# The last norm of a two-block transformer kernel, moved to tokens on the partitions

## The edit

The features' tiles of h and of the feed-forward output are brought to tokens on the partitions while the down projection runs. After each of the first four groups TensorE transposes one block of 128 tokens of h (eight transposes), and ScalarE copies the result into o_tok, which now holds all 512 tokens. ScalarE multiplies each evicted tile of ff by its gains in place; after the fifth group TensorE transposes the first four tiles (16 transposes), and ScalarE copies them to f_tok after the sixth. The last four tiles are transposed behind the last group and stay in PSUM. The mean is taken by four products with one column of 1/1024 each, so that it lands with tokens on the partitions, and the root works on 128 x 4 values. One scalar_tensor_tensor on each of eight pieces of 128 x 512 then scales and adds. The group loop on TensorE is written out in place of a loop of two passes.

```diff
--- before.py
+++ after.py
@@ -256,13 +256,19 @@
     def ffn_area(n, at):
         a = Area(at, end)
         hidden = a.take(f"hidh{n}", [P, FT, L], F32R), a.take(f"hidl{n}", [P, FT, L], F32R)
+        pre_at = a.at
         pre = a.take(f"pre{n}", [P, 2, L + 2])
         t1 = a.take(f"t1{n}", [P, 2, L])
         t2 = a.take(f"t2{n}", [P, L])
         b = Area(x_at, x_end)
-        return hidden, pre, t1, t2, b.take(f"ff{n}", [P, KT, L]) if n == 2 else None
+        if n < 2:
+            return hidden, pre, t1, t2, None
+        tok = b.take("o_tok", [P, NFULL, D]), place("f_tok", [P, NFULL, SEQ], F32, pre_at)[0]
+        return hidden, pre, t1, t2, (b.take("ff", [P, KT, SEQ]), *tok)
 
     ffn = [ffn_area(n, arena) for n in range(3)]
+    ff, o_tok, f_tok = ffn[2][4]
+    r_col = small[:, 54:58]
 
     a = Area(arena, end)
     yr = a.take("yr", [P, KT, L])
@@ -297,9 +303,6 @@
     m_t = post_t
     mh, ml = xh, xl
     mix = yr
-    a = Area(arena, end)
-    o_tok = a.take("o_tok", [P, 2, D])
-
     ps = ctx.enter_context(nc.psum_tensor("ps", [P, 8, 512], F32))
     flat = ps[:, :, :].rearrange("p b n -> p (b n)")
     scratch = nc.dram_tensor("c_scratch", (FOX_H, L), F32, kind="Internal").ap()
@@ -638,9 +641,8 @@
         down(PH_DOWN2, dram["w_ffn_out_2"][0])
         for c in range(NFULL):
             sp.wait_ge(s("o_tok_ready"), 2 * (c + 1))
-            sp.dma_start(out[0, P * c:P * (c + 1), :], o_tok[:, c % 2, :]).then_inc(s(f"stored{c % 2}"), 16)
-        for c in range(2):
-            sp.wait_ge(s(f"stored{c}"), 16 * NFULL // 2)
+            sp.dma_start(out[0, P * c:P * (c + 1), :], o_tok[:, c, :]).then_inc(s("stored"), 16)
+        sp.wait_ge(s("stored"), 16 * NFULL)
 
 
     def causal_pv(out_main, out_tail, vt, pt, width):
@@ -1003,18 +1005,37 @@
         dense(PH_SBOUT, oh, ol, ("sb_o_done", 1))
         dense(PH_OUT, mh, ml, ("m_ready", 0))
         pe_sum(pe, 5, META)
-        feed_forward(2, PH_UP2, PH_DOWN2, 5, 6)
-        pe_sum(pe, 7, META)
-        for c in range(NFULL):
-            for g in range(2):
-                b = 2 * c + g
-                pe.wait_ge(s("out_ready"), KT)
-                if b >= 4:
-                    pe.wait_ge(s("o_tok_ready"), b - 3)
-                for m in range(4):
-                    last = nc.tensor.transpose(ps[:, 4 + b % 4, P * m:P * (m + 1)],
-                                               h[:, 4 * g + m, META + P * c:META + P * (c + 1)], ident)
-                last.then_inc(s("out_t"), 1)
+        dense(PH_UP2, xh, xl, ("x_ready", KT * 5), 6, META)
+
+        def turned_out(src, c, g, bank):
+            for m in range(4):
+                last = nc.tensor.transpose(ps[:, bank, P * m:P * (m + 1)], src(4 * g + m)[:, P * c:P * (c + 1)], ident)
+            return last
+
+        for m in range(KT):
+            pe_group(pe, PH_DOWN2, m // 4, m % 4, *ffn[2][0], ("hid_ready", FT * 2) if m == 0 else None)
+            if m < 4:
+                for g in range(2):
+                    if m >= 2:
+                        pe.wait_ge(s("h_kept"), 2 * m + g - 3)
+                    turned_out(lambda k: h[:, k, META:L], m, g, 4 + (2 * m + g) % 4).then_inc(s("h_turned"), 1)
+            elif m == 4:
+                pe.wait_ge(s("h_kept"), KT)
+                pe.wait_ge(s("ff_ready"), 4)
+                for c in range(NFULL):
+                    turned_out(lambda k: ff[:, k, :], c, 0, 4 + c).then_inc(s("ff_turned"), 1)
+        pe.wait_ge(s("ff_kept"), NFULL)
+        for m in range(4, KT):
+            pe.wait_ge(s("ff_ready"), m + 1)
+            for c in range(NFULL):
+                last = nc.tensor.transpose(ps[:, 4 + c, P * (m - 4):P * (m - 3)], ff[:, m, P * c:P * (c + 1)], ident)
+            if m == KT - 1:
+                pe.wait_ge(s("sq_used"), KT * 8 + 2)
+                for c in range(NFULL):
+                    mean = nc.tensor.matmul(ps[:, 1, c:c + 1], ssq[:, META + P * c:META + P * (c + 1)], mean_d[:, 0:1],
+                                            start=True, stop=True)
+                mean.then_inc(s("ssum"), 1)
+        last.then_inc(s("ff_turned"), 1)
 
 
     @block.scalar
@@ -1404,13 +1425,26 @@
         for m in range(KT):
             act_x(act, 6, m, m, ROW_FFNPRE, ("h_post", m + 1), META)
         up(2, PH_UP2, 6)
-        for i in range(2):
-            for mm in range(4):
-                for n in range(3):
-                    split_ahead(act, act_hi, PH_DOWN2, i, 3 * mm + n, i == 1)
-                act.wait_ge(s("psum_free"), evacuated(PH_DOWN2, i, mm))
-                act_square(act, 7, 4 * i + mm, mm, ffn[2][4][:, 4 * i + mm, :], META)
-        act_rstd(act, 7, META)
+        for m in range(KT):
+            i, mm = m // 4, m % 4
+            for n in range(3):
+                split_ahead(act, act_hi, PH_DOWN2, i, 3 * mm + n, i == 1)
+            if m < 4:
+                for g in range(2):
+                    act.wait_ge(s("h_turned"), 2 * m + g + 1)
+                    copy(o_tok[:, m, SEQ * g:SEQ * (g + 1)], ps[:, 4 + (2 * m + g) % 4, :]).then_inc(s("h_kept"), 1)
+            if m == KT - 1:
+                tables_for(act, "ln_exp")
+            act.wait_ge(s("psum_free"), evacuated(PH_DOWN2, i, mm))
+            act.wait_ge(s("sq_used"), KT * 7 + 1 + m)
+            nc.scalar.activation(sq[:, mm % 2, META:L], ff[:, m, :], ACT.Square).then_inc(s("sq_ready"), 1)
+            copy(ff[:, m, :], ff[:, m, :], scale=gains[:, ROW_FFNPOST + m:ROW_FFNPOST + m + 1]).then_inc(s("ff_ready"), 1)
+            if m == 5:
+                for c in range(NFULL):
+                    act.wait_ge(s("ff_turned"), c + 1)
+                    copy(f_tok[:, c, :], ps[:, 4 + c, :]).then_inc(s("ff_kept"), 1)
+        act.wait_ge(s("ssum"), 8)
+        act_rsqrt(act, ps[:, 1, 0:NFULL], r_col, r_col, eps, "rstd_ln", 7).then_inc(s("rstd_ready"), 1)
 
 
     @block.gpsimd
@@ -1967,21 +2001,21 @@
                 V.tensor_copy(mix[:, 4 * i + uj, META:L], out_of(PH_OUT, uj)).then_inc(s("psum_free"), 1)
         post_norm(dve, mix, ROW_MIXPOST, 5, 0, "h_post", 5, ROW_FFNPRE)
         up(2, PH_UP2, 6)
-        ff = ffn[2][4]
         for i in range(2):
             for mm in range(4):
                 for n in range(3):
                     split_ahead(dve, dve_lo, PH_DOWN2, i, 3 * mm + n, i == 1)
                 dve.wait_ge(s("mm_done"), group_end(PH_DOWN2, i, mm))
-                V.tensor_copy(ff[:, 4 * i + mm, META:L], out_of(PH_DOWN2, mm)).then_inc(s("psum_free"), 1)
-        post_norm(dve, ff, ROW_FFNPOST, 7, KT, "out_ready", None, None)
+                V.tensor_copy(ff[:, 4 * i + mm, :], out_of(PH_DOWN2, mm)).then_inc(s("psum_free"), 1)
+        dve.wait_ge(s("rstd_ready"), 8)
+        dve.wait_ge(s("h_kept"), KT)
+        dve.wait_ge(s("ff_kept"), NFULL)
+        dve.wait_ge(s("ff_turned"), NFULL + 1)
         for c in range(NFULL):
             for g in range(2):
-                b = 2 * c + g
-                dve.wait_ge(s("out_t"), b + 1)
-                if c >= 2:
-                    dve.wait_ge(s(f"stored{c % 2}"), 16)
-                V.tensor_copy(o_tok[:, c % 2, 512 * g:512 * (g + 1)], ps[:, 4 + b % 4, :]).then_inc(s("o_tok_ready"), 1)
+                o = o_tok[:, c, SEQ * g:SEQ * (g + 1)]
+                V.scalar_tensor_tensor(o, ps[:, 4 + c, :] if g else f_tok[:, c, :], r_col[:, c:c + 1], o, ALU.mult, ALU.add)\
+                    .then_inc(s("o_tok_ready"), 1)
 
 
 _INS = ["x", "meta_tokens", "fox_norm", "fox_w_in", "fox_b_f", "fox_q_gain", "fox_k_gain", "fox_w_out", "hgrn_norm",
```

## What the kernel has to compute

```python
def rmsnorm(x, g):
    xf = x.astype(jnp.float32)
    y = xf * lax.rsqrt(jnp.mean(xf * xf, axis=-1, keepdims=True) + NORM_EPS)
    return (y * g.astype(jnp.float32)).astype(x.dtype)

def swiglu(hn, w_ffn_in, w_ffn_out):
    a, b = jnp.split(hn @ w_ffn_in, 2, axis=-1)
    return (jax.nn.silu(a) * b) @ w_ffn_out

def second_block(...):
    ...
        ff = swiglu(rmsnorm(h, norm_ffn_pre[l]), w_ffn_in[l], w_ffn_out[l])
        h = h + rmsnorm(ff, norm_ffn_post[l])
    return h[:, N_META:]
```

## Baseline

| | before |
|---|---|
| median of 3 runs | 3085.65 us (3085.4 to 3087.3) |
| profiled execution | 3086.73 us, span 3085.0 us |
| PE busy | 2937.2 us (95%) |
| DVE, ACT, POOL busy | 1475.1 us (48%), 1080.7 us (35%), 207.5 us (7%) |
| behind the last group: scaling (L506), eight | 745 ns each |
| behind the last group: adding to h (L509), eight | 692 ns each |
| behind the last group: transposes (L1015), 32 | 5.9 us |
| behind the last group: copies out of PSUM (L1984), eight | 689 ns each |
| stores of the output, four of 512 KB | 2.6 us from issue to landing |

### One profiled run, no edit

The page is one execution under the profiler, slowest core; times in us unless marked ns, Lnnn a source line. Parts: engine busy times, 40 slices in busy tenths (PEclk is TensorE's granted clock), DMA queues, the critical chain, the costliest instruction groups (busy, mean ns, idle before and its releaser), DMA issues.

```text
span 3085.0 us, 46426 instructions
## 1 busy us (share of the span) xinstructions
PE 2937.2 (95%) x17893; PEld 2546.3 (83%) x17893; DVE 1475.1 (48%) x2064; ACT 1080.7 (35%) x1697; POOL 207.5 (7%) x169
## 2 busy tenths in 40 slices
PE   8999999999999867799999999999999999799997
PEld 7877779999999856699988887887788887588885
DVE  5545545554344566555553443653533335544423
ACT  4333324333233433343332232232444444332221
POOL 1000000000000122210001110010000000200000
PEclk9999989999999977799999999999999999899998
DMA  4222213332333200033333323322211112233331
GB/s 124 54 60 52 56 45 93 88 88 85 93 121 92 57 1 0 7 91 94 91 89 94 104 66 89 91 64 86 79 55 47 48 48 75 61 95 95 93 94 58
DMA packets 419422, 225.51 MB, mean 73 GB/s; under 512 B 7461, under 2 KB 416294, under 8 KB 419222
## 3 DMA queue, kind: packets, MB, share of 16 engines
q1 hardware_dynamic: 416310, 211.45, 23.9%
q0 software_dynamic: 2256, 10.32, 1.1%
q10 hardware_dynamic: 784, 2.75, 0.2%
HBM read 222.36 MB, written 2.13 MB: 73 GB/s over the span
## 4 chain that ended last, share of the span: by engine, by line
PE 90%; DVE 5%; issue 2%; ACT 1%; POOL 1%; DMA 0%; DVEq 0%; ACTq 0%; POOLq 0%
PE ps L429 39%; PE ps L425 33%; PE ps L731 2%; PE ps L942 2%; PE ps L823 2%; PE ps L900 1%; PE ps L963 1%; PE ps L931 1%; PE ps L649 1%; PE ps L733 1%; PE ps L743 1%; PE ps L867 1%; PE ps L836 1%; PE ps L847 1%; PE ps L714 1%
## 5 line engine op out<-in xcount | busy, mean ns | idle before, releaser
L397 DVE TENSOR_TENSOR wl<-raw,wh 128x1024 fp32r<-128x1024 f32 (+2 forms) x421 | 514.5, 1222 | 429.3 <-ACT wh L393 425.5
L393 ACT ACTIVATE wh<-raw 128x1024 fp32r<-128x1024 f32 (+2 forms) x421 | 426.0, 1012 | 762.2 <-PE ps L425 398.0
L429 PE MATMUL ps<-xh,wh 128*128 128x264 f32 x2736 | 566.0, 288 | 7.2 <-DVE xl L458 5.4
L429 PE MATMUL ps<-xl,wh 128*128 128x264 f32 x2736 | 559.3, 286 | 0.0
L429 PE MATMUL ps<-xh,wl 128*128 128x264 f32 x2736 | 558.9, 286 | 0.0
L429 PEld LDWEIGHTS ps<-xh,wh 128*128 128x128 f32 x2736 | 429.3, 189 | 16.1 <-issue 4.3
L429 PEld LDWEIGHTS ps<-xl,wh 128*128 128x128 f32 x2736 | 426.6, 189 | 0.0
L429 PEld LDWEIGHTS ps<-xh,wl 128*128 128x128 f32 x2736 | 425.5, 189 | 0.0
L425 PE MATMUL ps<-xh,wh 128*128 128x512 f32 x976 | 392.7, 402 | 17.6 <-DVE xl L458 13.8
L425 PE MATMUL ps<-xl,wh 128*128 128x512 f32 x976 | 388.5, 398 | 0.0
L425 PE MATMUL ps<-xh,wl 128*128 128x512 f32 x976 | 386.2, 396 | 0.0
(11 more groups left out here) (284 smaller groups left out, 3911.8 us busy)
## 6 DMA issues: line engine op xcount, KB each, us to landing
raw<-in_w_in SPq DMA_DIRECT2D x88, 512.0 KB, 4.0
raw<-in_ffn_w_gate SPq DMA_DIRECT2D x44, 512.0 KB, 3.8
raw<-in_ffn_w_up SPq DMA_DIRECT2D x44, 512.0 KB, 3.8
raw<-in_w_ffn_in SPq DMA_DIRECT2D x44, 512.0 KB, 3.8
raw<-in_fox_w_in SPq DMA_DIRECT2D x33, 512.0 KB, 4.1
raw<-in_hgrn_w_in SPq DMA_DIRECT2D x32, 512.0 KB, 4.1
raw<-in_ffn_w_down SPq DMA_DIRECT2D x32, 448.0 KB, 3.7
raw<-in_ffn_w_down SPq DMA_DIRECT2D x16, 512.0 KB, 4.0
```

What stands on the lines that cost most here:

```text
L393: nc.scalar.activation(wh[:, v % 2, 0:nk, :], raw[:, v % RAW_SLOTS, 0:nk, :], ACT.Copy).then_inc(s("w_hi"), 1)
L397: nc.vector.tensor_tensor(wl[:, v % 2, 0:nk, :], raw[:, v % RAW_SLOTS, 0:nk, :], wh[:, v % 2, 0:nk, :].bitcast(F32), ALU.subtract).then_in ...
L429: last = nc.tensor.matmul(ps[:, bank + b, 0:HALF], w[:, slot, kk, :], x[:, k, b * HALF:(b + 1) * HALF], start=first, stop=end_)
```

## Timing with the edit

Change in run time: -0.34%.

The kernel now takes 3075.35 us (median of 7, 3073.63 to 3077.56), against 3086.11 us (median of 7, 3085.4 to 3087.3) for the kernel before: a ratio of 0.9966, with a 95% interval of 0.9954 to 0.9977, so 10.5 us less (7.1 to 14.2). The profiled execution has a span of 3073.6 us, against 3085.0.

The account below looks back on a forecast made before the run. TensorE was taken to set the pace in the last down projection, with nothing overlapping matmuls in the tail behind it. Terms: 15.1 - 5.7 - 0.3 - 1.6 = 7.5 us less; forecast 3078.3 us, range 3075.3 to 3082.3.

Parts of the forecast that it names:

- The tail: Behind the last down projection's last matmul: 28.4 us would become 13.3 us, a gain of 15.1 us.
- scales ready: In the tail: with logarithm and exponential on four columns, the scales stand 4.3 us behind the last matmul.
- eight operations of 0.7 us: In the tail: eight VectorE operations of 0.7 us follow the scales, to 9.9 us.
- the last store: At the tail's end: keeps the 3.4 us between the end of the copies and the span's end.
- 48 transposes in the stream: In the last down projection on TensorE: 48 transposes at 0.119 us each cost 5.7 us.
- the changes of kind: In TensorE's stream in the last down projection: 0.3 us on top of the transposes' 5.7 us.
- The stop behind the sixth group: A scaled copy and four PSUM copies come first; next low half ready at 7.1 us, TensorE stalls 1.6 us.
- ScalarE's extra work behind the first four groups: In the last down projection: three extra operations and the transposes should just fit after each group.
- The way to slower: Stall behind sixth group drops the clock; last two groups, 30 us, run half as slow again: about 3093 us; slower 0.05.

## Looking back

### Why the prediction was right, and where its terms were off

**What set the time.** The main cause is that the tail behind the last matmul of the down projection, in which nothing overlapped with matmuls, fell from 28.4 to 13.1 us. Of these 15.2 us, 8.4 are the transposes and the copies out of PSUM that left the tail, 5.9 the step from 16 to eight VectorE operations, and 1.0 the shorter way to the root. (With two operations per piece put back into the changed kernel, 4.8 of the 5.9 us returned; the other 1.1 did not, as four of its scalings read SBUF and took 481 ns, not 746.) Against it stand 5.2 us for 48 transposes in the stream of TensorE, which set the pace there, and 0.7 us for one stop. That makes 9.3 us from the first eviction of the projection on; the timed gain, 10.5 us with an interval of 7.1 to 14.2, holds it. The two traces differ by another 2.1 us ahead of the projection. Nothing shows the change as their cause: with the same code ahead of the projection, the three profiled kernels that carry the change have their first eviction at 2947.8, 2950.7 and 2951.7, on both sides of the 2949.9 of the kernel before. One execution of the kernel before with only its group loop written out had it at 2947.4, and that kernel takes as long as the kernel before (ratio 1.0001).

**The tail, predicted 15.1 us less, measured 15.2.** Every term held: scales ready 4.3 us behind the last matmul (4.35), eight operations of 0.7 us (5.35 us in all, 0.67 each), the last store 3.4 us behind them (3.4). The 16 transposes left in the tail ended with the sum of squares, for which the mean had to wait anyway, and cost nothing. The chain of VectorE is needed for this end: with each piece's operation split in two it took 10.15 us in place of 5.35, with the end again 3.4 us behind. But the stores, which the prediction only let follow, have become as tight: from the first to the last the DMA engines hardly pause, at about 400 GB/s, 1.3 us for each block that VectorE finishes every 1.33 us. Which of the two would set the end if VectorE were faster still, no run shows.

**48 transposes in the stream, predicted 5.7 us and 0.3 for the changes of kind, measured 5.2.** Added by themselves to the kernel before, they made the projection 112.0 us long and not 106.8. The forecast took 0.119 us each from a busy sum over the 64 transposes of an earlier stage. In this stream eight in a row add 0.87 us, 0.109 each, and the changes of kind, for which the prediction had no row, cost nothing on top.

**The stop behind the sixth group, predicted 1.6 us, measured 0.6 to 0.7.** The prediction had TensorE wait there for the low half of the next weight unit, as ScalarE first copies four transposed tiles out of PSUM. This is the term that was mis-sized. The mechanism held: with these four copies moved behind the next weight split, the stop vanished and the two evictions stood 15.25 us apart in place of 15.93. But the low half was ready 5.9 us behind the start of the eviction and not 7.1. Four copies from PSUM took 1.94 us in a row and not 2.76, since the logarithm's 0.69 us was the wrong row to price them by, and the low half itself took 1.09 us and not the 1.44 read off the trace, because it no longer ran beside GpSimd's addition. A smaller miss went the other way: TensorE wanted the low half 5.3 us behind that start and not 5.5, as the next group's first matmul began 0.2 us ahead of the eviction. And the first matmul behind the stop took 0.11 us longer than the 0.23 us of its neighbours, which brings the 0.6 us of waiting to the 0.7 by which the group grew.

**ScalarE's extra work behind the first four groups, predicted to fit.** It did: these groups take 16.1 us each, and TensorE is busy for all of it.

**The way to slower, a clock that falls behind the stop and makes the last two groups half as long again.** It did not happen. The granted clock reads 1.00 (the 2.4 GHz level) in every window of the projection, that with the stop included; it falls towards 0.50 (1.2 GHz) only behind TensorE's last product, where the windows read 0.52 and 0.50 and TensorE has nothing left to do. The price given for it came from no row.

**The time.** Forecast 3078.3 us (7.5 less than the 3085.65 before would be 3078.15), measured 3075.35, and the range of 3075.3 to 3082.3 holds it by its very edge, which is luck: three of the seven runs lie below it. Of the 3 us between, 0.8 are transposes and their changes of kind, 0.9 the stop, and 0.1 the tail. The other 1.2 us have no cause that a run shows; they are less than the spread of single runs.

### What to carry to other kernels

Moving work from a tail into the stream of the busiest engine is paid in full on that engine: here 5.2 of the 15.2 us went back. It pays because the same step also took copies off the tail and let one operation do what two did; so price the stream's share one for one, and look for what the new layout saves besides. When an engine that prepares the next operands gets new work, place that work behind the preparation, not ahead of it: four copies in the wrong place made the only stop. And a cost in a pipelined stream is the growth in distance between two fixed events, not the mean duration of its records.

### What the runs showed of the hardware

VectorE's subtraction for the low half (128x896, two inputs in SBUF) took 1.44 us in the kernel before wherever GpSimd's addition, also from SBUF, ran beside it for a part, and 1.09 us elsewhere; after the change the two no longer meet and all 16 of that size average 1093 ns. In the Trainium skill, the GPSIMD Engine Reference, "1. Specifications", lists GpSimd's SBUF interfaces as shared with VectorE, with contention when VectorE has two SBUF inputs; the trace agrees, with 0.35 us more at each of six meetings, in which the two ran side by side for about 0.5 us.

Scaling 128x512 float32 values by a column took VectorE 481 ns out of SBUF and 746 ns out of PSUM. The Trainium skill, VectorE: DVE Perf Modes, "Why PSUM operands drop a tier", has the faster mode need both SBUF read ports, while PSUM has only one for VectorE; the two rows agree. With a second tensor to add, the same operation took 746 ns from either memory.

A transpose cost less in the stream at full clock than in the old tail. In the tail of the kernel before, the granted clock read 0.50 when the transposes began, and the first 16 took 3.69 us, 0.23 each; 16 in the projection of the change, at 1.00, took 1.75. Transposes alone also brought the clock back: TensorE ran nothing but the 32 of that tail, and the granted clock read 0.50 at the first of them and 1.00 at the last.

The same program ends up to 7 us apart from run to run (3082.61 to 3089.65 in 27 runs of the kernel before), and kernels with the same code ahead of the last projection reach it up to 4 us apart. A gain of 10 us in 3085 is clear in the medians; its parts are read only from stretches cut at common events.
